# A backbone's first mixer on one core: three fp32r matmuls a slice become one plain fp32 matmul

## The chip, the core and the metric

One core of a Trainium2 chip runs the whole program. The metric is the device time of one execution in microseconds; the profile is one such execution, taken by the hardware profiler. TensorE (PE) multiplies, with its weight loads (PEld) beside the matmuls; VectorE (DVE), ScalarE (ACT) and GpSimd (POOL) work on elements; SyncE (SP) issues transfers.

## What is computed

Two layers over 512 latent and 256 context tokens of width 1024. The first layer's mixer, which the change is about, projects the modulated tokens by one matrix, does a retention in four heads and a short gated convolution beside it, and projects back:

```python
q_l, k_l, v_l, g_l, gb_l, gc_l, x_l = jnp.split(a_lat @ w_in, EV_SPLITS, axis=-1)
...
scores = jnp.einsum('bnihd,bnjhd->bnhij', qc, kc) * decay_in
inner = jnp.einsum('bnhij,bnjhe->bnihe', scores, vc)
...
y_ret = (head_rmsnorm(ret).reshape(b, t, RET_V_W) * jax.nn.silu(g.astype(jnp.float32))).astype(g.dtype)
y_conv = gb * short_conv(gc * xt, conv_w)
return jnp.concatenate([y_ret, y_conv], axis=-1) @ w_out
```

Each layer ends in a PEER expert block: a query product per token, the best 16 keys for each of 8 heads, and for each token 128 gathered pairs of expert rows. The second layer's mixer is windowed attention. Everything is fp32.

## The kernel before

The program runs in four stages with barriers between them: the modulation rows of layer 0 (`modulation_stage`), the first mixer (`mixer0_stage`), the trunk (`trunk_stage`: the expert blocks of both layers, with the second mixer woven in) and a final norm. In each stage every engine runs its own list of instructions, written out by hand, and waits on semaphores; no scheduler reorders anything.

`mixer0_stage` has 6 tiles of 128 tokens. VectorE scales a tile (L277), GpSimd adds the shift (L293), TensorE transposes it (L312) and the result `aT` (1024 channels by 768 tokens) is kept. The input product has 6 column blocks of 512, each in two halves j of the contraction (4 slices of 128 each). Blocks 0 to 2 are 18 token units: a slice of `aT` is loaded as weights and 512 columns of w stream by. Blocks 3 to 5 are 24 channel units: 128 columns of w are the weights and 384 tokens of `aT` stream by. The output product has 2 blocks of 6 token tiles, again with 8 slices and 512 columns.

fp32 values are split for this into a high fp32r part and the low rest. `aT` is split when it is taken from PSUM: ScalarE writes `m0_aT_high` (L323), VectorE subtracts it and writes `m0_aT_low` (L282). A weight half is loaded by SP into `m0_w_low_plain` (L344), ScalarE rounds it to `m0_w_high` (L350), VectorE writes the rest over the plain values (L355, `m0_w_low`); there are two buffers of each. `product` (L363) then runs three matmuls a slice: high by high, low by high, high by low. The trace leaves out buffer numbers, so m0_ names stand there as m_.

Between the two products lies the retention, a loop over 32 items (head, kind, key tile): scores (L701), the decay multiply on VectorE by a strip (L822), values (L711). The strips come from DRAM into the place of `aT_high`, which is free only when the input product is done, so SP loads them then (L531, L532). From the fourth item on, each item also holds one eighth of a modulation group of layer 1: SP loads 24 pieces of 1 MB (L98) into two buffers, behind 16 small loads of terms (L107, L110) that go into a weight buffer, and TensorE multiplies them (L92). The convolution runs on GpSimd meanwhile. The retention output is transposed (L734), split again (L622, L840) and multiplied with the output weights; `residual` (L377, L379) adds it to h.

SP's list is one queue: weight half j is issued when half j-2 has been used, and the loads for the trunk stand at its end.

Of the kernel before, what the change touches and what calls it, by code (L numbers as in the profile page):

```python
# [263 lines left out]
def norm_modulate(dve, S, tag, h, a, ss, rows, PS, pairs, aTh, aTl, wh, wl):  # L264
# [8 lines left out]
    for t in range(NT + 2):  # L273
        if t < NT:
            if t >= 2:
                dve.wait_ge(S(tag + "_aT_ps"), t - 1)
            dve.scalar_tensor_tensor(a[:, t % 2], h[:, t], ss[:, 3, t:t + 1], rows[:, kind(t), 1], ALU.mult, ALU.mult)\  # L277
                .then_inc(S(tag + "_scaled"), 1)
        if t >= 2:
            dve.wait_ge(S(tag + "_aT_high"), t - 1)  # L280
            tile = slice((t - 2) * P, (t - 1) * P)
            dve.tensor_tensor(aTl[:, :, tile], norm_banks(PS, pairs[t - 2]), aTh[:, :, tile].bitcast(F32), ALU.subtract  # L282
                              ).then_inc(S(tag + "_aT"), 1)
        if t == 2:
            split_low(dve, S, tag, wh, wl, 0)
    split_low(dve, S, tag, wh, wl, 1)
# [48 lines left out]
def twins(nc, ctx, name, shape):  # L335


    with nc.sbuf_tensor(name + "_plain", shape, F32) as plain:
        pass
    return plain, ctx.enter_context(nc.sbuf_tensor(name, shape, F32R))  # L340


def load_half(sp, S, tag, wl, src, j, cols):
    sp.dma_start(wl[0][:, j % 2], src.rearrange("(k p) n -> p k n", p=P)[:, (j % 2) * KH:(j % 2 + 1) * KH, cols]  # L344
                 ).then_inc(S(f"{tag}_w{j % 2}"), 16)


def split_high(act, S, tag, wh, wl, j):
    act.wait_ge(S(f"{tag}_w{j % 2}"), 16 * (j // 2 + 1))
    act.activation(wh[:, j % 2], wl[0][:, j % 2], ACT.Copy).then_inc(S(tag + "_w_high"), 1)  # L350
# [16 lines left out]
def residual(dve, S, tag, h, PS, rows, tmp, tiles, bank, between):  # L367
# [88 lines left out]
def mixer0_stage(nc, S, A, h, ident, silu, mod_d, strips_d, arena, rows, mix_in, mix_out):  # L456

    n_in = 6
    with ExitStack() as ctx:
        def sb(name, shape, dt=F32):  # L460
            return ctx.enter_context(nc.sbuf_tensor("m0_" + name, shape, dt))
        plain_high, aTh = twins(nc, ctx, "m0_aT_high", [P, KC, TOK])
        plain_low, aTl = twins(nc, ctx, "m0_aT_low", [P, KC, TOK])
        wh = sb("w_high", [P, 2, KH, HALF], F32R)
        wl = twins(nc, ctx, "m0_w_low", [P, 2, KH, HALF])
        v, v_low = twins(nc, ctx, "m0_v", [P, NT, HALF])
# [18 lines left out]
        strips = plain_high[:].rearrange("p k n -> p (k n)").rearrange("p (h n) -> p h n", h=RET_HEADS)  # L485
        yr = plain_low[:, 0:4].rearrange("p k n -> p (k n)").rearrange("p (t n) -> p t n", t=NT)
        yc = plain_low[:, 4:8]

        yrTl = v_low[:].rearrange("p t n -> p (t n)").rearrange("p (k n) -> p k n", k=4)
# [5 lines left out]
        terms = wl[0][:, 1].rearrange("p k n -> p (k n)").rearrange("p (g n) -> p g n", g=GROUPS + 1)  # L495
# [13 lines left out]
        def _(sp):  # L509
# [8 lines left out]
            load_rows(sp, S, mod_d, rows, 0, 0, "m0_rows", parts=slice(0, 2))  # L518
            for j in range(2 * (n_in + 2)):
                if j >= 2:  # L520

                    c = (j - 2) // 2
                    if j % 2 == 0:
                        sp.wait_ge(S("m0_w_used"), c + 1)
                    elif c < n_in:
                        sp.wait_ge(S("m0_proj"), NT * (c + 1) if c < 3 else n_tok + n_ch * (c - 2))
                    else:
                        sp.wait_ge(S("m0_out"), NT)
                if j == 2 * n_in + 1:

                    sp.dma_start(strips[:, 0], strips_d[:, 0]).then_inc(S("m0_strip0"), 16)  # L531
# [1454 lines left out]
```

## Time and profile before

| | us |
|---|---|
| median of 3 runs (lowest, highest) | 3959.76 (3954.98, 3969.98) |
| the profiled execution | 3956.97 |
| its span, from first to last instruction | 3955.1 |

| stretch of the span | us |
|---|---|
| modulation of layer 0 | 0 to 84 |
| first mixer: norm and first transposes | 84 to 106 |
| input product | 106 to 314 |
| retention | 314 to 427 |
| output product | 427 to 492 |
| trunk and final norm | 494 to 3955 |

A row of a timeline says when an instruction started, how long it took, its engine and line, what it wrote from what, and how long the engine had been idle before it and on whose account. PE rows overlap: a matmul is reported until its results are drained, so the distance between starts is what one costs in a dense stretch.

### The profile page before, as it was taken

Reading aid. Unit: us, or ns where it says so; the run is one execution under the profiler, and the core shown is the slowest. Engines: PE = TensorE matmul, PEld = TensorE weight load, DVE = VectorE, ACT = ScalarE, POOL = GpSimd, SP = SyncE. Lnnn points to the kernel's source line nnn. Section 1 sums busy time; section 2 is a strip of 40 time slices with the busy share of each in tenths; the row PEclk is TensorE's granted clock in tenths of the full one; section 3 lists DMA queues with packets and bytes.
Section 4 is the critical chain, followed back from the end, with each engine's and each line's share of the span. In section 5 each row is a group of like instructions: output and inputs, shape, how many; then the busy total and the mean of one; then the engine's idle time right before and its main releaser. Section 6 shows DMA issues by size and latency. Waiting matters only on the chain. (4 is left out here: it accounts for less than half of the span.)

```text
span 3955.1 us, 41286 instructions
## 1 busy us (share of the span) xinstructions
PE 2850.4 (72%) x14677; PEld 976.8 (25%) x14677; DVE 2573.2 (65%) x5990; ACT 1365.7 (35%) x3356; POOL 1593.4 (40%) x1439
## 2 busy tenths in 40 slices
PE   4999956667667666765977688678878866666665
PEld 0794611112112111111323133122423311111110
DVE  3313468885885786687477667757775786686444
ACT  2220123333334233233245345333635433233222
POOL 0205024444444444444344445444445444444332
PEclk6999968678678767867978798788878967766666
DMA  9427369999999999999999999999899999999998
GB/s 371 130 88 275 114 260 421 421 412 421 419 418 414 420 416 406 420 416 412 416 394 369 414 420 351 419 420 419 316 415 389 398 421 417 421 419 406 421 421 335
DMA packets 222862, 1488.84 MB, mean 376 GB/s; under 512 B 27296, under 2 KB 27344, under 8 KB 52032
## 3 DMA queue, kind: packets, MB, share of 16 engines
q0 software_dynamic: 187712, 1352.80, 83.8%
q1 hardware_dynamic: 34832, 133.30, 8.8%
q8 instruction: 115, 1.88, 0.2%
q14 instruction: 91, 0.75, 0.0%
q10 hardware_dynamic: 112, 0.11, 0.0%
HBM read 1480.77 MB, written 15.83 MB: 378 GB/s over the span
## 5 line engine op out<-in xcount | busy, mean ns | idle before, releaser
L1441 PE MATMUL peer_py<-peer_ring,peer_diag 64*64 64x512 f32 x10240 | 1825.1, 811 | 983.1 <-ACT peer_diag L1250 925.2
L1198 POOL DMA_INDIRECT peer_ring<-in_uv_dram,peer_idx x1280 | 1443.6, 1128 | 1920.1 <-PE peer_py L1441 1777.5
L1711 DVE CUSTOM_DVE_ANT_0 peer_ring<-peer_ring,peer_f 128x1024 f32<-128x1024 f32 x1280 | 1557.5, 1227 | 839.2 <-DMA peer_ring<-in_uv_dram,peer_idx 830.6
L1246 ACT ACTIVATE peer_diag<-peer_stack,peer_u 128x64 f32<-128x64 f32 x1280 | 443.8, 347 | 1942.1 <-DVE peer_u L1711 1940.7
L1441 PEld LDWEIGHTS peer_py<-peer_ring,peer_diag 64*64 64x64 f32 x10240 | 349.8, 163 | 2299.2 <-ACT peer_diag L1250 2046.8
L1250 ACT ACTIVATE peer_diag<-peer_diag,peer_gate 128x64 f32<-128x64 f32 x1280 | 445.0, 348 | 46.6
L1411 PE MATMUL peer_pb<-arena,peer_fT 128*128 128x512 f32 x320 | 181.6, 658 | 1.2 <-ACT peer_fT L1218 1.2
L355 DVE TENSOR_TENSOR m_w_low<-m_w_low_plain,m_w_high 128x2048 fp32r<-128x2048 f32 x16 | 37.4, 2337 | 170.8 <-ACT m_w_high L350 170.8
L1796 DVE CUSTOM_DVE_ANT_0 peer_mix_flat<-mix_ps,peer_mix_mask,peer_mix_sink 128x512 f32<-128x512 f32 (+1 forms) x64 | 52.2, 815 | 106.0 <-PE mix_ps L1525 97.8
L1711 DVE DVE_READ_ACCUMULATOR2_ANT peer_u<- 128x1 f32 x1280 | 104.5, 82 | 0.0
L1535 PE MATMUL mix_ps<-peer_mix_flat,peer_mix_v 128*64 128x128 f32 x576 | 97.3, 327 | 0.0
L363 PE MATMUL m_ps<-m_w_high,m_aT_high 128*128 128x512 f32 x240 | 94.8, 395 | 2.7 <-DVE m_v L840 1.7
L363 PE MATMUL m_ps<-m_w_low,m_aT_high 128*128 128x512 f32 x240 | 94.1, 392 | 0.0
L1535 PEld LDWEIGHTS mix_ps<-peer_mix_flat,peer_mix_v 128*64 128x64 f32 x576 | 79.0, 166 | 55.5 <-issue 55.5
L1246 ACT ACT_TABLE_LOAD x66 | 84.7, 1283 | 2.9 <-DVE peer_u L1711 1.8
L350 ACT ACTIVATE m_w_high<-m_w_low_plain 128x2048 fp32r<-128x2048 f32 x16 | 30.7, 1916 | 152.0 <-DMA m_w_low_plain<-in_ev_w_in_dram 104.6
L1411 PEld LDWEIGHTS peer_pb<-arena,peer_fT 128*128 128x128 f32 x320 | 50.4, 193 | 131.1 <-issue 131.1
L1301 ACT ACTIVATE peer_mix_flat<-mix_ps 128x512 f32<-128x512 f32 x64 | 38.0, 594 | 122.2 <-PE mix_ps L1535 67.9
L363 PE MATMUL m_ps<-m_w_high,m_aT_low 128*128 128x512 f32 x192 | 75.4, 393 | 0.0
L363 PE MATMUL m_ps<-m_aT_low,m_w_high 128*128 128x384 f32 x192 | 64.1, 334 | 0.0
L363 PE MATMUL m_ps<-m_aT_high,m_w_high 128*128 128x384 f32 x192 | 64.1, 334 | 0.0
L363 PE MATMUL m_ps<-m_aT_high,m_w_low 128*128 128x384 f32 x192 | 64.1, 334 | 0.0
(210 smaller groups left out, 2624.0 us busy)
## 6 DMA issues: line engine op xcount, KB each, us to landing
mod_rows_sb<-in_ada_w_dram SPq DMA_DIRECT2D x33, 1024.0 KB, 4.9
peer_ring<-in_uv_dram,peer_idx POOLq DMA_INDIRECT x1280, 13.0
arena<-in_ada_w_dram SPq DMA_DIRECT2D x15, 1024.0 KB, 16.1
m_w_low_plain<-in_ev_w_in_dram SPq DMA_DIRECT2D x12, 1024.0 KB, 5.4
mod_rows_sb<-mix_in SPq DMA_DIRECT2D x18, 512.0 KB, 8.8
peer_mix_w<-mix_in SPq DMA_DIRECT2D x18, 512.0 KB, 8.9
arena<-in_peer_wq_dram SPq DMA_DIRECT2D x2, 4096.0 KB, 26.4
mod_rows_sb<-mix_out SPq DMA_DIRECT2D x16, 512.0 KB, 9.4
```

What stands on the lines that cost most here:

```text
L350: act.activation(wh[:, j % 2], wl[0][:, j % 2], ACT.Copy).then_inc(S(tag + "_w_high"), 1)
L355: dve.tensor_tensor(wl[1][:, j % 2], wl[0][:, j % 2], wh[:, j % 2].bitcast(F32), ALU.subtract).then_inc(S(tag + "_w_low"), 1)
L363: ins = pe.matmul(out, l, r, start=j % 2 == 0 and kl == 0 and m == 0, stop=j % 2 == 1 and kl == KH - 1 and m == 2)
L1198: pool.indirect_dma_start(ring[:, n % RING], None, A["uv"], bass.IndirectOffsetOnAxis(idx[:, i % 2, hd, k:k + 1], 0)).then_inc(sem(f"lande ...
L1246: act.activation(diag[:, n % RING], stack[:], ACT.Gelu, scale=u[:, n % RING:n % RING + 1]).then_inc(sem("gelu"), 1)
L1250: act.activation(diag[:, n % RING], diag[:, n % RING], ACT.Copy, scale=gate[:, i % 2, hd, k:k + 1]).then_inc(sem("diag"), 1)
L1301: ins = act.activation(pT[:, 0:HALF], PM[:, 2], ACT.Copy)
L1411: ins = pe.matmul(PB[:, part], fT[:, k], wq[:, k, part * HALF:(part + 1) * HALF], start=k == 0, stop=k == KC - 1)
L1441: ins = pe.matmul(PY[strip(c), r], diag[strip(r), n % RING], ring[strip(r), n % RING, D + c * HALF:D + (c + 1) * HALF], start=s == 0, stop ...
L1535: ins = pe.matmul(out_half(i), v[:, t, 2 * c + x], pT[:, n * P:(n + 1) * P], start=n == 0, stop=n == len(tiles) - 1)
L1711: dve.tensor_tensor_reduce(x, x, f[:, i % 2], 1.0, 0.0, ALU.mult, ALU.add, u[:, n % RING:n % RING + 1]).then_inc(sem("dot"), 1)
L1796: dve.tensor_tensor_reduce(pr[:, i % PR, 0:CTX + n], both_keys(n), mask[:, 0:CTX + n], -SCALE, sink[:, 1, hd:hd + 1], ALU.add, ALU.min, st ...
```

## The change

The splits go. `aT`, the weights and v are kept in plain fp32, and `product` runs one matmul a slice. ScalarE copies `aT` from PSUM and nothing is subtracted; ScalarE's and VectorE's weight splits are gone (L350, L355), and so is the split of the convolution output (L626, L844). The weights have four half buffers, which TensorE waits for directly; the strips have a tile of their own, loaded behind the fifth half; after the input product the tile of `aT` holds the retention and convolution outputs, and the tile of the strips the transposed retention output. The terms of layer 1's modulation go into the fourth weight buffer, whose last half (j = 15) is loaded after them.

```diff
-def norm_evacuate(act, S, tag, PS, pairs, aTh, wh, wl):
+def norm_evacuate(act, S, tag, PS, pairs, aT):
 
     for t in range(NT):
         act.wait_ge(S(tag + "_aT_ps"), t + 1)
-        act.activation(aTh[:, :, t * P:(t + 1) * P], norm_banks(PS, pairs[t]), ACT.Copy).then_inc(S(tag + "_aT_high"), 1)
-        if t == 0:
-            split_high(act, S, tag, wh, wl, 0)
-    split_high(act, S, tag, wh, wl, 1)
...
+        act.activation(aT[:, :, t * P:(t + 1) * P], norm_banks(PS, pairs[t]), ACT.Copy).then_inc(S(tag + "_aT"), 1)
...
+W_BUFFERS = 4
+
+
+def load_half(sp, S, tag, w, src, j, cols):
+    sp.dma_start(w[:, j % W_BUFFERS], src.rearrange("(k p) n -> p k n", p=P)[:, (j % 2) * KH:(j % 2 + 1) * KH, cols]
+                 ).then_inc(S(f"{tag}_w{j % W_BUFFERS}"), 16)
+
+
+def wait_half(pe, S, tag, j):
+    pe.wait_ge(S(f"{tag}_w{j % W_BUFFERS}"), 16 * (j // W_BUFFERS + 1))
 
 
 def product(pe, out, x, y, j):
 
     for kl in range(KH):
-        (xh, xl), (yh, yl) = x(kl), y(kl)
-        for m, (l, r) in enumerate(((xh, yh), (xl, yh), (xh, yl))):
-            ins = pe.matmul(out, l, r, start=j % 2 == 0 and kl == 0 and m == 0, stop=j % 2 == 1 and kl == KH - 1 and m == 2)
+        ins = pe.matmul(out, x(kl), y(kl), start=j % 2 == 0 and kl == 0, stop=j % 2 == 1 and kl == KH - 1)
     return ins
...
-        plain_high, aTh = twins(nc, ctx, "m0_aT_high", [P, KC, TOK])
-        plain_low, aTl = twins(nc, ctx, "m0_aT_low", [P, KC, TOK])
-        wh = sb("w_high", [P, 2, KH, HALF], F32R)
-        wl = twins(nc, ctx, "m0_w_low", [P, 2, KH, HALF])
-        v, v_low = twins(nc, ctx, "m0_v", [P, NT, HALF])
+        aT = sb("aT", [P, KC, TOK])
+        decays = sb("decays", [P, KC, TOK])
+        w = sb("w", [P, W_BUFFERS, KH, HALF])
+        v = sb("v", [P, NT, HALF])
...
+            for j in range(2 * n_in + 3):
+                if j >= W_BUFFERS:
+                    used(j - W_BUFFERS)
+                load(j)
...
+                if j == W_BUFFERS:
+                    sp.dma_start(strips, strips_d).then_inc(S("m0_strips"), 16)
+            used(2 * n_in - 1)
+            load_group_terms(sp, A, 1, mod1_bias, mod1_gain, S("mod1_terms"))
+            sp.wait_ge(S("m0_a"), NT)
+            for n in range(GROUPS * KC):
+                if n >= 2:
+                    sp.wait_ge(S("mod1_mm"), n - 1)
+                load_piece(sp, A, 1, n // KC, n % KC, pieces[n % 2]).then_inc(S(f"mod1_piece{n % 2}"), 16)
+            sp.wait_ge(S("mod1_rows"), GROUPS)
+            load(2 * n_in + 3)
             load_peer()
...
             for j in range(4):
-                pe.wait_ge(S("m0_w_low"), 2 * n_in + j + 1)
+                wait_half(pe, S, T, 2 * n_in + j)
                 if j == 1:
-                    pe.wait_ge(S("m0_yT"), NT + 1)
+                    pe.wait_ge(S("m0_conv_out"), 4)
...
-                    dve.wait_ge(S("m0_strip0"), 16)
-                if i == CT + NT:
+                    dve.wait_ge(S("m0_proj"), n_tok + 3 * n_ch)
                     dve.wait_ge(S("m0_strips"), 16)
```

SP's queue in the first mixer before, from the modulation rows to the first terms (L344 are weight halves, L531 and L532 the strips, L107 and L110 the terms):

```order
L413 DMA mod_rows_sb<-mod_rows 128x2048 x2
L344 DMA m_w_low_plain<-in_ev_w_in_dram 128x4x512 x2
L545 DMA m_tables<-in_rope_cos_dram 128x4x64
L546 DMA m_tables<-in_rope_sin_dram 128x4x64
L547 DMA m_cw<-in_conv_wT_dram 128x4x3
L413 DMA mod_rows_sb<-mod_rows 128x1024 x2
L344 DMA m_w_low_plain<-in_ev_w_in_dram 128x4x512 x10
L344 DMA m_w_low_plain<-in_ev_w_out_dram 128x4x512
L531 DMA m_aT_high_plain<-decay_strips 128x1536
L532 DMA m_aT_high_plain<-decay_strips 128x4608
L107 DMA m_w_low_plain<-in_ada_b_dram 2x512 x3
```

The same place of SP's queue after (L324 are weight halves, L511 the strips):

```order
L383 DMA mod_rows_sb<-mod_rows 128x2048 x2
L324 DMA m_w<-in_ev_w_in_dram 128x4x512 x2
L506 DMA m_tables<-in_rope_cos_dram 128x4x64
L507 DMA m_tables<-in_rope_sin_dram 128x4x64
L508 DMA m_cw<-in_conv_wT_dram 128x4x3
L383 DMA mod_rows_sb<-mod_rows 128x1024 x2
L324 DMA m_w<-in_ev_w_in_dram 128x4x512 x3
L511 DMA m_decays<-decay_strips 128x6144
L324 DMA m_w<-in_ev_w_in_dram 128x4x512 x7
L324 DMA m_w<-in_ev_w_out_dram 128x4x512 x3
L107 DMA m_w<-in_ada_b_dram 2x512 x3
```

The strips moved from behind the input product to behind the fifth half, as one transfer, and three output halves in place of one stand ahead of the terms.

ScalarE's last instructions of the first mixer before, from the last head's norm on (L622 takes the transposed retention output, L350 splits output weights, L626 the convolution output):

```order
L619 ACTIVATE m_hs<-m_hs 128x4
L622 ACTIVATE m_aT_high<-m_ps 128x4x128 x6
L350 ACTIVATE m_w_high<-m_w_low_plain 128x2048
L626 ACTIVATE m_aT_high<-m_aT_low_plain 128x3072
L350 ACTIVATE m_w_high<-m_w_low_plain 128x2048 x2
```

The same place of ScalarE after:

```order
L580 ACTIVATE m_hs<-m_hs 128x4
L578 ACTIVATE m_sq<-m_ps 128x256
L580 ACTIVATE m_hs<-m_hs 128x2
L578 ACTIVATE m_sq<-m_ps 128x512
L580 ACTIVATE m_hs<-m_hs 128x4
L583 ACTIVATE m_decays<-m_ps 128x4x128 x6
```

The six copies are ScalarE's last work of the stage; TensorE waits for them and no longer for VectorE's subtraction behind each.

## Rows read from the trace of the kernel before

**Rows 1.** Page: costliest groups, count, busy us, mean ns, idle before and releaser.

```profile
L1711 DVE CUSTOM_DVE_ANT_0 peer_ring<-peer_ring,peer_f 128x1024 f32<-128x1024 f32 x1280 | 1557.5, 1227 | 839.2 <-DMA peer_ring<-in_uv_dram,peer_idx 830.6
...
L355 DVE TENSOR_TENSOR m_w_low<-m_w_low_plain,m_w_high 128x2048 fp32r<-128x2048 f32 x16 | 37.4, 2337 | 170.8 <-ACT m_w_high L350 170.8
```

**Rows 2.** Busy time by stretch; last three columns PEclk, DMA share, GB/s.

```profile
340.00:360.00 20.00, 18.30 (x112) 8.20 (x115) 10.60 (x18) 1.19 (x3) 19.29 (x13) 1.00 0.94 327
...
112.00:160.00 48.00, 48.00 (x221) 39.87 (x220) 22.29 (x33) 8.38 (x6) 10.04 (x12) 1.00 0.46 143
...
220.00:300.00 80.00, 80.00 (x464) 80.00 (x463) 11.46 (x5) 16.66 (x21) 1.66 (x3) 1.00 0.22 69
...
426.80:492.40 65.60, 65.58 (x288) 53.99 (x288) 24.99 (x26) 7.30 (x4) 0.00 (x0) 1.00 0.32 120
```

**Rows 3.** TensorE's waits, 105 to 500 us: total us, times, longest.

```profile
PE peer_pb L1403 <- DVE peer_f L1658: 6.3, 1, 6.3
...
PE m_ps L363 <- DVE m_v L840: 1.7, 1, 1.7
...
PE m_ps L363 <- DVE m_w_low L355: 0.2, 1, 0.2
```

**Rows 4.** Timeline: first and last row of forty fp32r triples, width 512.

```profile
126.25 0.39 PE L363 MATMUL m_ps<-m_w_high,m_aT_high 128*128 128x512 f32 x1
...
153.45 0.39 PE L363 MATMUL m_ps<-m_w_high,m_aT_high 128*128 128x512 f32 x1
```

**Rows 5.** Timeline: first and last row of 28 fp32r triples, width 384.

```profile
298.73 0.33 PE L363 MATMUL m_ps<-m_aT_low,m_w_high 128*128 128x384 f32 x1
...
313.29 0.34 PE L363 MATMUL m_ps<-m_aT_low,m_w_high 128*128 128x384 f32 x1
```

**Rows 6.** Timeline of the first query product: plain fp32, matmuls merged, loads single.

```profile
501.78 15.99 PE L1411 MATMUL peer_pb<-arena,peer_fT 128*128 128x512 f32 x32 [1.21 <-ACT peer_fT L1218]
...
507.75 0.19 PEld L1411 LDWEIGHTS peer_pb<-arena,peer_fT 128*128 128x128 f32 x1 [0.24 <-issue]
...
516.76 0.19 PEld L1411 LDWEIGHTS peer_pb<-arena,peer_fT 128*128 128x128 f32 x1 [0.24 <-issue]
```

**Rows 7.** Timeline from the input product's end into the retention.

```profile
313.66 0.34 SPq L531 DMA_DIRECT2D m_aT_high_plain<-decay_strips  x1
...
314.51 1.03 SPq L107 DMA_DIRECT2D m_w_low_plain<-in_ada_b_dram  x3
...
318.08 0.76 DVE L822 TENSOR_TENSOR m_a<-m_ps,m_aT_high_plain 128x256 f32<-128x256 f32 x2 [3.86 <-DMA m_aT_high_plain<-decay_strips]
...
319.70 25.72 SPq L98 DMA_DIRECT2D mod_rows_sb<-in_ada_w_dram  x7
...
328.36 1.89 PE L92 MATMUL m_ps<-mod_rows_sb,silu 128*2 128x512 f32 x8 [1.42 <-DMA mod_rows_sb<-in_ada_w_dram]
```

**Rows 8.** Transfers of 60 to 500 us: KB each, median us to landing.

```profile
mod_rows_sb<-in_ada_w_dram SPq DMA_DIRECT2D x24, 1024.0 KB, 4.8
m_w_low_plain<-in_ev_w_in_dram SPq DMA_DIRECT2D x12, 1024.0 KB, 5.4
...
m_aT_high_plain<-decay_strips SPq DMA_DIRECT2D x1, 2304.0 KB, 10.3
```

**Rows 9.** Busy time by stretch at the retention's start.

```profile
317.00:319.00 2.00, 0.44 (x2) 0.45 (x3) 0.76 (x2) 0.00 (x0) 2.00 (x1) 0.78 1.12 479
319.00:321.00 2.00, 2.00 (x6) 0.98 (x5) 0.00 (x0) 0.00 (x0) 1.92 (x2) 0.50 1.03 437
...
335.00:337.00 2.00, 2.00 (x12) 0.61 (x5) 0.21 (x1) 0.00 (x0) 1.92 (x3) 0.95 0.28 41
```

**Rows 10.** Timeline ahead of the output product.

```profile
423.49 2.31 ACT L622 ACTIVATE m_aT_high<-m_ps 128x512 fp32r<-128x512 f32 x4 [0.26 <-PE m_ps L734]
424.12 2.63 DVE L840 TENSOR_TENSOR m_v<-m_ps,m_aT_high 128x512 fp32r<-128x512 f32 x4 [0.16 <-ACT m_aT_high L622]
```

More of the change, by code:

```diff
@@ L261, in norm_squares, with norm_modulate @@
     act.activation(ss[:, 2], ss[:, 1], ACT.Sqrt).then_inc(S(tag + "_squares"), 1)
-def norm_modulate(dve, S, tag, h, a, ss, rows, PS, pairs, aTh, aTl, wh, wl):
+def norm_modulate(dve, S, tag, h, a, ss, rows):
     dve.wait_ge(S(tag + "_squares"), NT)
@@ L272, in norm_modulate @@
     dve.wait_ge(S(tag + "_rows"), 32)
[L273 to L278, printed above, removed]
-        if t >= 2:
[L280 to L286, printed above, removed]
+    for t in range(NT):
+        if t >= 2:
+            dve.wait_ge(S(tag + "_aT_ps"), t - 1)
+        dve.scalar_tensor_tensor(a[:, t % 2], h[:, t], ss[:, 3, t:t + 1], rows[:, kind(t), 1], ALU.mult, ALU.mult)\
+            .then_inc(S(tag + "_scaled"), 1)
 def norm_shift(pool, S, tag, a, rows):
@@ L332 @@
 KH = KC // 2
[L335 to L350, printed above, removed]
@@ L358, in product, with residual @@
 def product(pe, out, x, y, j):
     for kl in range(KH):
[L361 to L363 removed]
+        ins = pe.matmul(out, x(kl), y(kl), start=j % 2 == 0 and kl == 0, stop=j % 2 == 1 and kl == KH - 1)
     return ins
[L367 removed]
+def residual(dve, S, tag, h, PS, rows, tmp, tiles, bank):
@@ L483, in mixer0_stage @@
         PT = a[:].rearrange("p a (b n) -> p (a b) n", b=2)
[L485 to L489, printed above, removed]
+        strips = decays[:].rearrange("p k n -> p (k n)").rearrange("p (h n) -> p h n", h=RET_HEADS)
+        yr = aT[:, 0:4].rearrange("p k n -> p (k n)").rearrange("p (t n) -> p t n", t=NT)
+        yc = aT[:, 4:8]
+        yrT = decays[:, 0:4]
         T = "m0"
@@ L516, in load_peer, with used, load @@
                 load_ahead_for_peer(sp, S, A, mod_d, arena, 0)
[L518 to L531, printed above, removed]
-                    sp.dma_start(strips[:, 1:], strips_d[:, 1:]).then_inc(S("m0_strips"), 16)
-                    load_group_terms(sp, A, 1, mod1_bias, mod1_gain, S("mod1_terms"))
-                    sp.wait_ge(S("m0_a"), NT)
-                    for n in range(GROUPS * KC):
-                        if n >= 2:
-                            sp.wait_ge(S("mod1_mm"), n - 1)
-                        load_piece(sp, A, 1, n // KC, n % KC, pieces[n % 2]).then_inc(S(f"mod1_piece{n % 2}"), 16)
-                    sp.wait_ge(S("mod1_rows"), GROUPS)
+            def used(j):
+                c = j // 2
+                if j % 2 == 0:
+                    sp.wait_ge(S("m0_w_used"), c + 1)
+                else:
+                    sp.wait_ge(S("m0_proj"), NT * (c + 1) if c < 3 else n_tok + n_ch * (c - 2))
+            def load(j):
                 n = j // 2
@@ L542, in _ @@
                 c = (n if n < n_in else n - n_in) * HALF
-                load_half(sp, S, T, wl, src, j, slice(c, c + HALF))
+                load_half(sp, S, T, w, src, j, slice(c, c + HALF))
+            load_rows(sp, S, mod_d, rows, 0, 0, "m0_rows", parts=slice(0, 2))
+            for j in range(2 * n_in + 3):
+                if j >= W_BUFFERS:
+                    used(j - W_BUFFERS)
+                load(j)
                 if j == 1:
@@ L758, in _ @@
         def _(dve):
-            norm_modulate(dve, S, T, h, a, ss, rows, PS, norm_pairs, aTh, aTl, wh, wl)
-            split_low(dve, S, T, wh, wl, 2)
+            norm_modulate(dve, S, T, h, a, ss, rows)
             dve.wait_ge(S("m0_tabs"), 80)
@@ L771, in _ @@
                     dve.sem_inc(S("m0_qk"), 1)
-            for j in range(3, 2 * n_in + 1):
-                split_low(dve, S, T, wh, wl, j)
             for i in range(n_ch):
@@ L836, in _ @@
             head_norm(RET_HEADS - 1, 1)
-            for t in range(NT):
-                dve.wait_ge(S("m0_yT_high"), t + 1)
-                tile = slice(t * P, (t + 1) * P)
-                dve.tensor_tensor(yrTl[:, :, tile], PS[:, yT_bank[t]].rearrange("p (b n) -> p b n", b=4), aTh[:, 0:4, tile].bitcast(F32),
-                                  ALU.subtract).then_inc(S("m0_yT"), 1)
-            split_low(dve, S, T, wh, wl, 2 * n_in + 1)
-            dve.wait_ge(S("m0_yT_high"), NT + 1)
-            dve.tensor_tensor(aTl[:, 4:8], yc, aTh[:, 4:8].bitcast(F32), ALU.subtract).then_inc(S("m0_yT"), 1)
-            split_low(dve, S, T, wh, wl, 2 * n_in + 2)
             dve.wait_ge(S("m0_P"), len(items))
             dve.wait_ge(S("m0_pv"), len(items))
-            residual(dve, S, T, h, PS, rows, PT, list(range(NT)), lambda n: n % 8, lambda: split_low(dve, S, T, wh, wl, 2 * n_in + 3))
+            residual(dve, S, T, h, PS, rows, PT, list(range(NT)), lambda n: n % 8)
 TS = NH * TOPK
```

43 lines of the change are left out of this document (10 added, 33 removed).

## The prediction

> **What bounds the kernel now.** I read the busy time by stretch first, then TensorE's waits, then single rows. The first mixer runs from about 84 to 494 us; behind it lies the trunk (to 3955 us), which gathers expert rows and whose largest VectorE group waits for exactly those gathers [rows 1]. The change touches no line of the trunk, so the question is how much later or earlier the trunk starts.
>
> Inside the mixer TensorE is the limit. It is busy 48.00 of 48 us in 112 to 160, 80.00 of 80 in 220 to 300, and 65.58 of 65.60 in the output product, all at granted clock 1.00 (2.4 GHz) [rows 2]. From 105 to 500 us its waits for the operands of the products are small: 0.2 us for the first split weight half and 1.7 us for the last split of the transposed retention output; the longest wait there, 6.3 us, is the trunk's first, and the others belong to the retention between the two products [rows 3]. VectorE spends 37.4 us on the low parts of the weights, mostly waiting for ScalarE's high parts [rows 1], but TensorE hardly ever waits for either. So the splits lie under its stream, and taking them away pays almost nothing; what counts is how long TensorE streams.
>
> **The products, part by part.** Before, a product of one 128-row slice is three fp32r rows; after, it is one plain fp32 matmul.
>
> A triple of width 512: forty triples start between 126.25 and 153.45 us, so one takes 27.20 / 40 = 0.680 us, 0.2267 a row [rows 4]. A triple of width 384: the row of 298.73 and that of 313.29 are 28 triples apart, 14.56 / 28 = 0.520 us, 0.1733 a row [rows 5].
>
> Plain fp32 of the same shape (128x128 against 128x512) is in the trunk's first query product. There 16 matmuls of the program show as 32 rows, two for each [rows 6]. At full clock its weight loads start at 507.75 and at 516.76 us with 20 between them: 9.01 / 21 = 0.429 us a row, 0.858 us a matmul [rows 6]. The engine's own row, 592 ns, is no pitch, because neighbours overlap.
>
> For width 384 plain fp32 has no dense row here. Below: in proportion, 0.429 x 384 / 512 = 0.3218 us a row, 0.6436 a matmul. Above: the two fp32r pitches differ by 0.0533 us for 128 columns, so 384 columns stream in 0.160 and 0.0133 us of a row doesn't shrink with the width; a plain row with two such streams and that fixed part takes 0.3333, a matmul 0.6667. I take 0.6436, since at 512 the plain row (0.429 against 2 x 0.2133) shows almost none of the fixed part.
>
> The counts: in the input product 18 token units x 8 slices = 144 of width 512, and 24 channel units x 8 = 192 of width 384; in the output product 12 x 8 = 96 of width 512.
> - tokens: 144 x (0.858 - 0.680) = +25.6 us
> - channels: 192 x (0.6436 - 0.520) = +23.7 us (+28.1 by the upper bound)
> - output: 96 x 0.178 = +17.1 us
>
> All of it is on the path, since TensorE has no free time in these stretches. Sum +66.4 us.
>
> The Trainium skill, "FP8 and Floating Point Precision", section "TensorE Precision Notes", says that true fp32 takes four passes through the array. By a pure count of passes against the three rows of before, the ratio would be 4/3; the rows above give 0.858 / 0.680 = 1.26. It is rival 4 below.
>
> **What it gives back.** (1) The first product no longer waits for a split: -0.2 us [rows 3]. The rest of the start stays, because the third tile comes from GpSimd's shift, and neither that nor the transposes change.
>
> (2) The retention's start. TensorE ends the input product at 313.63 [rows 5]; VectorE's first decay multiply waits for the first strip until 318.08, 3.86 us [rows 7]. Afterwards the strips have long landed: SP issues them behind the fifth half, well over 150 us ahead of need, and a transfer of that size took 10.3 us [rows 8]. But removing this wait doesn't shift the stage by 3.86 us, because the next thing is late: the fourth item of the loop holds the first modulation piece, which starts at 328.36, 14.7 us after the product's end [rows 7]. SP issues that piece at 319.70 [rows 7]: 0.85 us for the two strip transfers, 5.2 us for the sixteen small loads of terms, which stay. The piece then takes 8.66 us because 3 MB of strips are ahead of it; alone such a 1 MB load lands in 4.8 to 5.4 us at the median [rows 8], two together a little later. So the piece comes 0.85 us earlier plus some 1.7 to 3.7 us: 2.5 to 4.5 us. TensorE has then done its three first items and waits some 4 us, so its clock should fall as now (it goes from 1.00 to 0.50 between 317 and 319, behind a wait of 3 us, and is back at 335 to 337 [rows 9]). Should it stay up, TensorE's work from 328.36 to about 335, now at the half clock, takes half as long, 3.2 us less. Between -2.5 and -7.7 us I take -4, near the first. From there on the items go at TensorE's pace (18.30 of 20 us busy in 340 to 360 [rows 2]), and nothing in them changes.
>
> (3) Before the output product TensorE waits for VectorE's six subtractions, which end at 426.75; ScalarE's last copy of a transposed tile ends at 425.80 [rows 10]. Now the copy is enough: -1.0 us. The weight halves for it lie in three buffers from before the retention; the fourth is loaded behind the last modulation row, which hardly moves against the output product, and is needed 60 us later.
>
> (4) The new waits cost nothing. A half now has 4 buffers: load j waits until half j-4 is used. With a half taking some 20 us, the fifth load is issued 60 us ahead of its use and lands in 5.4 us at the median, the strips behind it in 10.3 [rows 8]. If that cover went, each late half would cost its landing, 5 us. The strips share the transfer engines with GpSimd's relaying of weights (DMA share 0.46 in that stretch [rows 2]), which nobody reads before the trunk. The trunk's query weights are now loaded before the output product, where they were loaded under it; hidden both times.
>
> Sum: +66.4 - 0.2 - 4 - 1 = +61 us. The ends: 66.4 - 0.2 - 7.7 - 1.3 = +57 and 66.4 + 4.4 - 2.5 - 0.5 = +68. The profiled execution took 3956.97 us, so 4018 (4014 to 4025) in its terms; the median of the runs is 2.8 us higher, so 4021. I say 4020.
>
> **Rivals.**
> 1. Weight loads set the pace, and fewer of them make it faster. In 220 to 300 us the loads are busy 80.00 of 80 us [rows 2], and the change takes three loads a slice to two. If they set the pace, a row keeps 0.1733 or 0.2267 us: 192 x 0.1733 = -33.3 and 240 x 0.2267 = -54.4, with the 5 us above 3957 - 93 = 3864, +2.8 = 3867. It decides where a plain row's stream is shorter than its load. Against it: the plain loads last 0.19 us and stand idle for 0.24 us before the next, at a pitch of 0.429 [rows 6]. 2%. If it held for the channel units alone: -33.3 + 42.7 - 5 = +4, 3964, no change: 1%.
> The Trainium skill, "Perfetto Trace Analysis", section "Identifying the Most-Contended Engine", has TensorE's headroom judged by the busy share of weight loads and not by that of matmuls. By that the channel stretch would be bound by loads.
> 2. Width 384 costs as much as 512: 192 x (0.858 - 0.520) = +64.9 in place of 23.7, 4061. Nothing in the trace speaks for it but the lack of a row. 3%.
> 3. Denser fp32 lowers the granted clock, say to 0.85 over some 340 us of products: +60, 4080. For it: the clock does stand at 0.50 for 7 us of busy plain fp32 behind 319 [rows 9]. Against it: plain fp32 at 1.00 in 340 to 360 [rows 2], and the unchanged pitch of the query product [rows 6]. 3%.
> 4. A plain matmul costs 4/3 of a triple, 0.907: one third of 144 x 0.68 + 192 x 0.52 + 96 x 0.68 = 263 us is +87.7, less 5: 4042. The row of 0.429 speaks against it. 2%.
> 5. The change doesn't do what it says, in that halves or strips come late after all: each 5 to 10 us, some of twelve halves, 4050 or so. The counts of (4) speak against it. 2%.
>
> **How the numbers follow.** My forecast has 87%. A measurement tells about 0.5% (20 us) from no change. Faster by over that: 2%. Within: 1%. Slower: 97%. The range takes the ends of the sum on the median, 4017 to 4028, and the scatter of single runs, 3955 to 3970: 4011 to 4033. It leaves out the rivals, 13%.
>
> **What would show it.** In the profile after: plain rows with a pitch of 0.429 and 0.322 us, two for each matmul; the input product some 49 us longer and without gaps; weight loads no longer fully busy in the channel units; the first modulation some 10 to 12 us behind the product's end in place of 14.7; the output product 82 us long in place of 65.6; trunk unchanged in length. Wrong would be a pitch for 384 far from 0.322, a granted clock under 1.00 in the products, or waits for weight halves.

## The result, and the profile after

The changed kernel takes 4018.10 us (median; 4012.96 to 4018.54) against 3958.28 us of before (3954.98 to 3969.98): a ratio of 1.0139, 95% interval 1.0127 to 1.0151, so slower by 1.4%. The forecast was 4020 in 4011 to 4033. The profiled execution has a span of 4016.0 us, 60.9 more than before; the sum of the prediction was +61. By stages, each from the start of its first TensorE row to the next stage's (the product's end is 0.84 us, the idle time of that row, ahead of the first scores):

| us | before | after | difference | forecast |
|---|---|---|---|---|
| start of the input product | 105.90 | 105.45 | -0.45 | -0.2 |
| input product | 207.73 | 256.45 | +48.72 | +49.3 |
| its end to the last transposes | 107.00 | 104.19 | -2.81 | -4 |
| last transposes to the output product | 6.17 | 5.25 | -0.92 | -1.0 |
| output product to the trunk's first row | 71.84 | 88.93 | +17.09 | +17.1 |
| trunk to the end of the span | 3456.46 | 3455.73 | -0.73 | 0 |

**The products.** The page of after has the two forms of the input product as groups: matmul rows and their count, then busy us and mean ns, then idle time ahead and its cause. (The first group also holds 96 rows of the output product.)

```profile
L335 PE MATMUL m_ps<-m_w,m_aT 128*128 128x512 f32 x384 | 167.2, 596 | 0.8 <-issue 0.8
...
L335 PE MATMUL m_ps<-m_aT,m_w 128*128 128x384 f32 x384 | 124.0, 486 | 0.0
```

The second line is the 192 channel matmuls as 384 rows without a gap: 124.0 / 384 = 0.323 us a row, where the prediction took 0.3218 in proportion to the width and kept 0.3333 as the upper bound. Of width 512 the weight loads of the output product give the pitch (timeline of after, first and last of 26 loads):

```profile
480.46 0.19 PEld L335 LDWEIGHTS m_ps<-m_w,m_decays 128*128 128x128 f32 x1 [0.24 <-issue]
...
491.19 0.19 PEld L335 LDWEIGHTS m_ps<-m_w,m_decays 128*128 128x128 f32 x1 [0.24 <-issue]
```

10.73 / 25 = 0.429 us, the pitch of the trunk's query product [rows 6].

Of the +48.72 the channel rows, from 213.60 us in before and from 237.90 in after to the product's end, have 24.0 (forecast +23.7) and the token part has 24.7 (forecast +25.6). The token part begins at 1.2 GHz in both kernels, for some 4.0 us in before (granted clock 0.67 over its first 6 us) and some 2.4 in after (0.80). Half of that is lost, so at full speed the product would take some 205.7 and 255.2 us by this estimate: +49.5, and the forecast was +49.3. In e8 below, the same program as after with the clock at 1.00 from the first row on, it takes 255.26.

Busy time by stretch (PE, PEld, DVE, ACT, POOL, then PEclk, DMA share, GB/s) shows how the loads now stand:

```profile
240.00:340.00 100.00, 100.00 (x311) 58.92 (x311) 0.00 (x0) 7.86 (x16) 0.00 (x0) 1.00 0.16 52
...
480.00:500.00 20.00, 20.00 (x48) 8.93 (x47) 2.24 (x4) 0.00 (x0) 0.00 (x0) 1.00 0.00 1
```

Matmuls fill both stretches at granted clock 1.00, and the loads, 80.00 of 80 us before [rows 2], are busy for 58.92 of 100. VectorE is idle in the first stretch, and no time comes of it. TensorE's waits of 105 to 570 us (total, times, longest), beside [rows 3]:

```profile
PE m_ps L92 <- DMA mod_rows_sb<-in_ada_w_dram: 6.2, 8, 3.0
PE m_ps L689 <- DVE m_aT L754: 3.2, 1, 3.2
PE m_ps L666 <- DVE m_a L772: 1.8, 2, 1.6
...
PE m_ps L335 <- ACT m_decays L583: 0.7, 1, 0.7
```

The view has no row for a weight half: TensorE waited for none.

**The retention's start.** Timeline of after, beside [rows 7] (start, us, engine and line, idle time ahead and its releaser):

```profile
361.93 0.90 SPq L107 DMA_DIRECT2D m_w<-in_ada_b_dram  x3
...
363.55 0.76 DVE L772 TENSOR_TENSOR m_a<-m_ps,m_decays 128x256 f32<-128x256 f32 x2 [1.06 <-PE m_ps L656]
...
366.72 0.84 SPq L98 DMA_DIRECT2D mod_rows_sb<-in_ada_w_dram  x2
...
371.53 1.04 PE L92 MATMUL m_ps<-mod_rows_sb,silu 128*2 128x512 f32 x4 [2.96 <-DMA mod_rows_sb<-in_ada_w_dram]
```

The decay multiply waits for its scores and no longer for a strip. The first piece is issued 4.8 us behind the product's end (6.1 before) and used 4.8 us later (8.7 before): 9.6 us in all, where before took 14.7 and the forecast said 10 to 12. That is 5.1 us earlier, yet the last transposes come only 2.8 us earlier. The clock took back the rest. By stretch, after:

```profile
369.00:371.00 2.00, 0.00 (x0) 0.00 (x0) 0.00 (x0) 0.00 (x0) 1.90 (x2) 0.92 0.99 414
371.00:373.00 2.00, 1.47 (x8) 0.11 (x8) 0.00 (x0) 0.00 (x0) 1.92 (x3) 0.50 1.02 434
...
383.00:385.00 2.00, 2.00 (x11) 0.40 (x10) 0.00 (x0) 0.00 (x0) 1.92 (x3) 0.66 0.20 82
385.00:387.00 2.00, 2.00 (x14) 1.08 (x16) 0.69 (x1) 0.00 (x0) 1.92 (x2) 1.00 0.61 119
```

It fell in the pause ahead of the first piece, as forecast, but it was back only at about 384.4. TensorE's timeline of after shows what ran at 1.2 GHz (a piece takes 1.89 us then, 1.04 at 2.4 GHz):

```profile
371.53 1.89 PE L92 MATMUL m_ps<-mod_rows_sb,silu 128*2 128x512 f32 x8 [2.96 <-DMA mod_rows_sb<-in_ada_w_dram]
...
377.35 1.89 PE L92 MATMUL m_ps<-mod_rows_sb,silu 128*2 128x512 f32 x8
...
383.18 1.59 PE L92 MATMUL m_ps<-mod_rows_sb,silu 128*2 128x512 f32 x8
384.70 1.12 PE L656 MATMUL m_ps<-arena 64*128 64x512 f32 x2
```

The same view of before, behind the first piece at 328.36 [rows 7]:

```profile
334.18 1.52 PE L92 MATMUL m_ps<-mod_rows_sb,silu 128*2 128x512 f32 x8
335.63 0.69 PE L701 MATMUL m_ps<-arena 64*128 64x512 f32 x1
```

Before, the clock came back in the second piece, 6.9 us behind the start of the first (to 335.2, from the 0.95 of 335 to 337 in [rows 9]); after, in the third, 12.9 us behind it. Six more microseconds at half speed are 3 us of time: 5.1 - 3 = 2.1 estimated, 2.8 measured. Counted from its fall, by the same rows and [rows 9], the clock did not stay low longer: 17.1 us in before (318.1 to 335.2), 13.7 in after (370.7 to 384.4). But in before 10.2 of them lay ahead of the first piece, where TensorE still had to wait 1.42 us for it [rows 7]; in after 0.8 did.

**Ahead of the output product.** Timeline of after, then of before:

```profile
466.09 4.50 PE L689 MATMUL m_ps<-ident,m_aT 128*128 128x128 f32 x24 [3.23 <-DVE m_aT L754]
...
469.69 1.59 ACT L583 ACTIVATE m_decays<-m_ps 128x512 f32<-128x512 f32 x3 [0.26 <-PE m_ps L689]
...
471.34 1.55 PE L335 MATMUL m_ps<-m_w,m_decays 128*128 128x512 f32 x3 [0.74 <-ACT m_decays L583]
```

```profile
420.63 4.44 PE L734 MATMUL m_ps<-ident,m_aT_low_plain 128*128 128x128 f32 x24 [3.22 <-DVE m_aT_low_plain L803]
426.80 0.50 PE L363 MATMUL m_ps<-m_w_high,m_aT_high 128*128 128x512 f32 x1 [1.74 <-DVE m_v L840]
```

The wait behind the copies is 0.74 us in place of 1.74: the term of -1.0.

### The profile page after: what moved, and what is told of

It is laid out like the page before. It is cut to its first block and busy times, and to the rows that moved or that the text cites. A ratio compares the mean times of both kernels' runs of the same rounds, so it can differ in the third digit from the quotient of the medians.

```text
span 4016.0 us, 40375 instructions
## 1 busy us (share of the span) xinstructions
PE 2906.7 (72%) x14245; PEld 901.1 (22%) x14245; DVE 2520.3 (63%) x5961; ACT 1335.2 (33%) x3339; POOL 1592.8 (40%) x1439
## 5 line engine op out<-in xcount | busy, mean ns | idle before, releaser
L335 PE MATMUL m_ps<-m_w,m_aT 128*128 128x512 f32 x384 | 167.2, 596 | 0.8 <-issue 0.8
L335 PE MATMUL m_ps<-m_aT,m_w 128*128 128x384 f32 x384 | 124.0, 486 | 0.0
L335 PEld LDWEIGHTS m_ps<-m_w,m_aT 128*128 128x128 f32 x384 | 73.1, 192 | 91.2 <-issue 91.2
L335 PEld LDWEIGHTS m_ps<-m_aT,m_w 128*128 128x128 f32 x384 | 73.0, 190 | 51.1 <-issue 0.5
L1603 DVE MAX8 peer_top<-peer_scores 128x8 f32<-128x128 f32 x160 | 46.2, 289 | 25.2 <-ACT peer_scores L1175 25.1
L535 POOL TENSOR_SCALAR m_aT<-arena,m_cw 128x768 f32<-128x768 f32 x4 | 8.8, 2204 | 133.2 <-DVE arena L731 133.2
L1627 DVE TENSOR_TENSOR peer_hot<-peer_hot,peer_topf 128x512 f32<-128x512 f32 x80 | 55.9, 699 | 2.7
```

The costliest lines, as they stand in the source:

```text
L335: ins = pe.matmul(out, x(kl), y(kl), start=j % 2 == 0 and kl == 0, stop=j % 2 == 1 and kl == KH - 1)
L1603: link(dve.max(out[:, 0:8], values))
L1627: link(dve.tensor_tensor(hot[:], hot[:], topf[:].rearrange("p c (o m) -> p c o m", o=1).broadcast_to([P, 2, TOPK, TOPK]), ALU.mult))
```

## The experiments

### 1. The product alone

`e1_plain_product_only` is the kernel before with the new arithmetic only. All splits and the late strips stay; the low parts are left out of the product.

```diff
-        for m, (l, r) in enumerate(((xh, yh), (xl, yh), (xh, yl))):
-            ins = pe.matmul(out, l, r, start=j % 2 == 0 and kl == 0 and m == 0, stop=j % 2 == 1 and kl == KH - 1 and m == 2)
+        ins = pe.matmul(out, xh.bitcast(F32), yh.bitcast(F32), start=j % 2 == 0 and kl == 0, stop=j % 2 == 1 and kl == KH - 1)
```

> The kernel before with one edit: each slice is one plain fp32 matmul of the two high parts; every split, load and wait stays as it was (the low parts are left out of the product). Stream theory: input product +49, output product +17, the retention between them unchanged, so +66 us against before, 4024, some 5 to 6 us above the changed kernel. Rival, that the removed splits or the four buffers make up part of the +60: it would come out below the changed kernel, 4018 or less; rival, that the other edits cost time and the product little: under 4000.

Measured: 4029.90 us (4025.44 to 4032.06), ratio 1.0174 [1.0158, 1.0191]. The input product takes 257.16 us and the output product 88.93, so +49.4 and +17.1: the product accounts for the whole rise, with every split still running under it. After, without the splits, takes 256.45 us for the input product. The 0.7 us between them is the start at half speed (granted clock 0.69 over e1's first 6 us, some 3.7 us at half speed and 1.9 lost): without it e1 would take some 255.3 by the same estimate, and after 255.2. A stretch of its channel units has the same picture as after:

```profile
260.00:300.00 40.00, 40.00 (x125) 23.57 (x125) 4.58 (x2) 7.53 (x10) 0.00 (x0) 1.00 0.16 53
```

The total is 6 us over the expectation. Five of them lie in the retention: 112.03 us from the product's end to the last transposes in place of 107.0. Part 4 takes that up.

### 2. Do weight loads set the pace?

Both kernels, with each channel matmul of 384 columns cut into two of 192: twice the loads, the same columns. First the changed kernel (`e5_after_two_loads`); the edit in before (`e6_before_two_loads`) is the same inside the loop over the three operand pairs.

```diff
+        n = 3 * P // parts
+        for p in range(parts):
+            ins = pe.matmul(out[:, p * n:(p + 1) * n], l, r[:, p * n:(p + 1) * n], start=first and p == 0, stop=last, skip_group_check=True)
...
```

> The changed kernel with each matmul of the channel units cut into two of 192 columns: the same columns, twice the weight loads (768 rows instead of 384). Stream theory: a row takes half of 0.3226 plus almost nothing, 0.162 us, 124.6 us in all against 123.9: +1 us, 4019. Load theory: if a load of 0.19 us sets the pace once the stream is shorter than it, 768 x 0.19 = 146 us: +22 us, 4040.

> The kernel before with each fp32r matmul of the channel units cut into two of 192 columns: the same columns, 1152 loads instead of 576. Stream theory: a row takes 0.080 us of stream and the fixed 0.0133, 107.5 us in all against 99.8: +8 us, 3966. Load theory, that the loads (busy 80.00 of 80 us) set the pitch of 0.1733: each row keeps it, 199.6 us, +100 us, 4058. A pitch between is the price of a load in a dense stretch.

Measured: e5 4022.11 us (4013.12 to 4027.54), ratio 1.0159 [1.0142, 1.0176]; its first scores start at 364.66 where after has 362.74, of which 0.1 us is a later start, so doubling the loads cost the input product 1.8 us. e6 3988.01 us (3986.39 to 3997.48), ratio 1.0076 [1.0059, 1.0093]; scores at 342.16 against 314.47, +27.7 us. A stretch of channel units in e5, then in e6:

```profile
240.00:320.00 80.00, 80.00 (x494) 80.00 (x494) 0.00 (x0) 7.21 (x15) 0.00 (x0) 1.00 0.16 53
```

```profile
240.00:320.00 80.00, 80.00 (x719) 80.00 (x718) 9.17 (x4) 14.43 (x20) 0.00 (x0) 1.00 0.13 41
```

In e5 the loads are "busy" 80.00 of 80 us, and a row of 192 columns has a pitch of 80 / 494 = 0.162, half that of 384. The busy share went from 59% to 100%, and the price was under 2%. In e6 a row of 192 has 80 / 719 = 0.1113 us, where the row of 384 had 0.1733 [rows 5]: less than the 0.19 us that its load is reported to last. So in before, too, loads at 80.00 of 80 were not the limit; had they been, two rows would take 0.347 and not 0.223. But the stream alone, by the line through the pitches of 512 and 384 (0.0133 + 0.160 x 192 / 384 = 0.0933), doesn't explain 0.1113 either: rows this short pay about 0.018 us more. A load can thus take no more than 0.1113 us of a dense stream; whether it takes that much, or another cost of short rows is added, no run shows. Rival 1 falls, and of the two expectations for e6 neither number holds (+8 and +100 against +27.7).

By the Trainium skill, "Perfetto Trace Analysis", section "Identifying the Most-Contended Engine", TensorE's headroom is read from the busy share of weight loads, beside the share of its peak rate that the matmuls use. The first of the two misleads here: the share of loads stood at 59% in after, where matmuls filled 100.00 of 100 us and left no room, and went to 100% in e5 for 1.8 us; here the measurement decides against that share.

### 3. Strips and pieces, late and ahead

`e2_strips_late` is the changed kernel with the strips issued behind the input product again, as one transfer; `e7_strips_late_two` uses the two transfers and two waits of before, which undoes that part cleanly. The edit of e7:

```diff
-                if j == W_BUFFERS:
-                    sp.dma_start(strips, strips_d).then_inc(S("m0_strips"), 16)
             used(2 * n_in - 1)
+            sp.dma_start(strips[:, 0], strips_d[:, 0]).then_inc(S("m0_strip0"), 16)
+            sp.dma_start(strips[:, 1:], strips_d[:, 1:]).then_inc(S("m0_strips"), 16)
...
+                    dve.wait_ge(S("m0_strip0"), 16)
+                if i == CT + NT:
                     dve.wait_ge(S("m0_strips"), 16)
```

> The changed kernel with the strips loaded behind the input product again, as one transfer. Theory: the first modulation starts 14 to 15 us behind the product's end instead of 9.6, and the retention up to its last transposes lasts 107 us instead of 104.2: +3 us, 4021. Rival, that the strip wait was worth its whole 3.9 us: +4; rival, that it was worth nothing because the next wait hides it: 0. The trace decides between these, the times are too coarse.

> The changed kernel, but the decay strips are loaded behind the input product again, in the two transfers of before (the first head's, then the other three), and VectorE waits for the first and then for the second as before. Nothing else changes. Theory (the strips ahead of need gave the retention's start only what is left of a late first modulation piece): the first decay multiply waits again, by some 4 us; the first modulation piece starts some 14.7 us behind the product's end, as before, in place of 9.6; the time from the product's end to the last transposes is 107 us as before in place of 104.2, so the whole is 4021, +3 on the changed kernel. Rival (the strips' early load also costs the input product or the trunk something, or the order of two transfers against one explains nothing): like the earlier kernel with one late transfer, 112 us in the retention and 4027.

Measured: e2 4027.49 us (4023.79 to 4030.92), ratio 1.0170 [1.0154, 1.0187]; e7 4027.23 us (4024.99 to 4029.86), ratio 1.0168 [1.0138, 1.0198]. In e2 VectorE's first multiply waits for all 3 MB:

```profile
371.35 0.76 DVE L771 TENSOR_TENSOR m_a<-m_ps,m_decays 128x256 f32<-128x256 f32 x2 [9.54 <-DMA m_decays<-decay_strips]
```

which is why it says little on the change. In e7 the start of the retention is that of before:

```profile
367.08 0.76 DVE L774 TENSOR_TENSOR m_a<-m_ps,m_decays 128x256 f32<-128x256 f32 x2 [3.80 <-DMA m_decays<-decay_strips]
...
377.70 1.04 PE L92 MATMUL m_ps<-mod_rows_sb,silu 128*2 128x512 f32 x4 [1.76 <-DMA mod_rows_sb<-in_ada_w_dram]
```

The wait of 3.80 us is back, and the first piece comes 15.0 us behind the product's end (362.69), as the theory has it. But the retention takes 111.9 us and not 107, and the total is that of the rival. Where the 4.9 us lie, part 4 shows.

`e3_pieces_ahead` is the changed kernel with the first two modulation pieces loaded ahead too, behind the fifth half, so that TensorE needn't pause for them.

```diff
                 if j == W_BUFFERS:
+                    sp.wait_ge(S("m0_a"), NT)
+                    for n in range(2):
+                        load_piece(sp, A, 1, 0, n, pieces[n]).then_inc(S(f"mod1_piece{n}"), 16)
                     sp.dma_start(strips, strips_d).then_inc(S("m0_strips"), 16)
...
+            for n in range(2, GROUPS * KC):
+                sp.wait_ge(S("mod1_mm"), n - 1)
                 load_piece(sp, A, 1, n // KC, n % KC, pieces[n % 2]).then_inc(S(f"mod1_piece{n % 2}"), 16)
```

> The changed kernel with the first two modulation pieces loaded ahead too, beside the strips (their place is free since the norm). Theory: the wait of 3.0 us ahead of the first modulation goes, TensorE's clock stays at 1.00 over the retention's start, where it now stands at the half for 12.7 us of work (6.3 us lost): -9 us, 4009. Rival, that the clock falls there whatever the wait, because of the kind of work: only -3 us, 4015. Rival, that the third piece is then what comes late: nothing.

Measured: 4012.92 us (4010.56 to 4016.17), ratio 1.0133 [1.0116, 1.0149], 5 us under after and not 9. The first piece starts without a wait and at full speed,

```profile
369.45 1.04 PE L92 MATMUL m_ps<-mod_rows_sb,silu 128*2 128x512 f32 x8
```

6.6 us behind the product's end (362.84), and the granted clock is 1.00 throughout the start. So the theory holds there; the 4 us were lost late in the retention (98.9 us in place of 95).

`e4_before_ahead` is the kernel before, splits and all, with the part of the strips that the first three items need in a small tile of its own and the first two pieces loaded ahead.

```diff
+        first = sb("first", [P, 7 * P])
...
+                if j == 4:
+                    sp.wait_ge(S("m0_a"), NT)
+                    for m in range(2):
+                        load_piece(sp, A, 1, 0, m, pieces[m]).then_inc(S(f"mod1_piece{m}"), 16)
+                    sp.dma_start(first[:, 0:3 * P], strips_d[:, 0, 2 * P:5 * P]).then_inc(S("m0_first"), 16)
+                    sp.dma_start(first[:, 3 * P:], strips_d[:, 0, SL + P:SL + SC]).then_inc(S("m0_first"), 16)
...
+                strip = first[:, x:x + nq] if i < 3 else strips[:, hd, x:x + nq]
```

> The kernel before, splits and all, with what the first three decay multiplies need of the strips (896 columns) and the first two modulation pieces loaded ahead; the strips follow late as before. Theory: the first modulation starts some 6.5 us behind the product's end instead of 14.7 and the clock stays up, so the retention up to its last transposes takes 95 to 96 us instead of 107: -11 us, 3947. Rival, that 3 MB of late strips hold up the third and fourth piece and the clock falls there: -4 us, 3954.

Measured: 3952.89 us (3947.24 to 3960.79), ratio 0.9983 [0.9974, 0.9993]: faster than both kernels, than before by 0.2%. The first piece starts 6.6 us behind the product's end (313.54), but TensorE waits for the third, which is issued behind the strips that are still loaded late:

```profile
320.11 1.04 PE L92 MATMUL m_ps<-mod_rows_sb,silu 128*2 128x512 f32 x8
...
328.47 1.89 PE L92 MATMUL m_ps<-mod_rows_sb,silu 128*2 128x512 f32 x8 [2.06 <-DMA mod_rows_sb<-in_ada_w_dram]
```

The clock falls there instead, 0.74 on average in this stretch:

```profile
323.50:333.50 10.00, 7.93 (x33) 3.08 (x26) 2.16 (x5) 0.20 (x1) 9.71 (x7) 0.74 0.73 259
```

Of the 11 us expected, 6.6 came (retention 100.4 us): the rival, that late strips hold up later pieces, holds in part (it said 4).

### 4. The late fall of the clock

In e1, e2, e3 and e7 the retention was some 4 to 5 us longer than expected, and in each the granted clock was low where the modulation's last rows are finished, 85 to 110 us behind the product's end. To see whether that belongs to a kernel or to an execution, e1, e3, e7, before and after were profiled once more, unchanged.

> The changed kernel as it is, once more, for its clock late in the retention. Theory (the fall of the granted clock in the last 30 us of the retention, seen where the modulation's rows end in three kernels and not in the changed one, hangs on the kernel's own order of waits and repeats from one execution to the next): clock 1.00 until some 100 us behind the input product's end and 0.83 on average behind it, retention 104 us. Rival (it varies from one execution to the next): a fall to about 0.58 to 0.67 for 10 us and 107 to 112 us.

> The kernel before with one plain fp32 matmul of the high parts in the products (the low parts left out) and all splits in place, once more, for its clock late in the retention. Theory (the late fall repeats): clock near 0.58 for 10 us some 100 us behind the product's end, retention 112 us. Rival (it varies): clock 1.00 there, retention 107 us.

> The changed kernel with the first two modulation pieces loaded ahead, once more, for its clock late in the retention. Theory (the late fall repeats): clock about 0.67 for 10 us some 90 us behind the product's end, retention 99 us. Rival (it varies): clock 1.00 there, retention 95 us.

> The kernel before as it is, once more, for its retention. Theory A (the plain product itself makes the retention behind it longer, through the clock, by some 3 to 5 us; with the splits and late strips it takes 107 us each time): 107 us from the product's end to the last transposes, no clock below 0.80 over 10 us late in the retention. Theory B (the late fall of the clock comes in any of these kernels, by chance of the execution): 107 to 112 us.

> The changed kernel with the strips behind the input product in two transfers, once more, for its retention. Theory A (plain product ahead of late strips): 110 to 112 us. Theory B (chance of the execution): 107 us, without a late fall of the clock.

From the product's end to the last transposes:

| kernel | first execution | the repeat | total of the repeat |
|---|---|---|---|
| before | 107.0 | 112.1 (e11) | 3966.73 |
| after | 104.2 | 104.0 (e8) | 4014.74 |
| plain product only | 112.0 | 109.6 (e9) | 4030.41 |
| strips late, two transfers | 111.9 | 111.4 (e12) | 4020.22 |
| pieces ahead | 98.9 | 95.0 (e10) | 4008.95 |

e3's stretches of low clock, then the same place of its repeat e10:

```profile
442.84:452.84 10.00, 8.42 (x38) 5.29 (x38) 7.96 (x15) 0.20 (x1) 2.00 (x4) 0.90 0.37 118
452.84:462.84 10.00, 6.78 (x26) 4.86 (x26) 2.85 (x8) 0.80 (x2) 0.00 (x0) 0.67 0.85 316
```

```profile
441.83:451.83 10.00, 8.42 (x40) 4.77 (x39) 7.68 (x16) 0.20 (x1) 2.00 (x4) 1.00 0.46 156
451.83:461.83 10.00, 6.19 (x40) 5.76 (x39) 2.71 (x8) 4.02 (x8) 0.00 (x0) 0.83 0.99 394
```

One program, once with the full fall and once with only the short one at the end that every profile has: 3.9 us apart, and without the full fall e10 hits the 95 us that the theory gave. Before does the same. What TensorE did ahead of the place is alike: VectorE finishes the modulation's last group (L121, L126), the decay multiply is late, and TensorE waits for it. Before, then its repeat e11:

```profile
411.01 1.16 PE L711 MATMUL m_ps<-m_v_plain,m_a 128*128 128x128 f32 x8 [1.58 <-DVE m_a L822]
```

```profile
412.33 2.05 PE L711 MATMUL m_ps<-m_v_plain,m_a 128*128 128x128 f32 x8 [1.58 <-DVE m_a L822]
```

and the clock over that pause, in the two:

```profile
409.63:411.63 2.00, 0.62 (x5) 0.62 (x6) 1.60 (x4) 0.11 (x1) 1.23 (x3) 1.00 0.16 20
411.63:413.63 2.00, 2.00 (x10) 1.06 (x10) 1.75 (x5) 0.09 (x1) 0.76 (x2) 1.00 0.90 328
...
421.63:423.63 2.00, 2.00 (x11) 2.00 (x10) 1.06 (x2) 1.34 (x3) 0.00 (x0) 0.50 0.00 0
```

```profile
410.62:412.62 2.00, 0.42 (x2) 0.29 (x2) 1.73 (x4) 0.00 (x0) 0.91 (x2) 0.94 0.05 6
412.62:414.62 2.00, 2.00 (x9) 1.78 (x9) 1.54 (x5) 0.20 (x1) 1.10 (x3) 0.50 0.86 267
420.62:422.62 2.00, 2.00 (x11) 2.00 (x11) 0.50 (x1) 0.00 (x0) 0.00 (x0) 0.50 0.03 8
```

The same pause of 1.58 us, of the same cause, is followed by 2.4 GHz in one execution and by 10 us at 1.2 GHz in the other. (The 0.50 of before at 421.63 is the short fall, behind the pause of 3.22 us ahead of the last transposes.) From the row behind the pause to the last transposes before takes 9.62 us (to 420.63) and e11 14.35 (to 426.68): 4.7 us for the fall alone. The wait of 1.58 us stands in every other profile too. So the theory that the fall belongs to a kernel's own order is wrong: one program runs with it and without it. It costs 4 to 5 us, which is what e1, e3 and e7 had over their expectations in the retention. Where their chips are on record, the two profiles of a pair come from different chips (e1 and e9, e3 and e10, e7 and e12), so whether the chip or the single execution decides is not shown; on the chip of e9, e6 and e7 had the fall. (e9 has no full fall and is still 2.6 us over: at the retention's start its clock came back 12.7 us behind the first piece, in e1, the same program, 8.3.) The Trainium skill, "TensorE: Matmul & The Clock Gate", section "What's actually happening", says of a kernel's start that the same kernel runs different numbers of matmuls at the low clock from one run to the next. These pairs agree in kind, behind a pause within the kernel.

Open: with the strips late (before, e1, e2, e6, e7 and the repeats) the full fall came in six of eight profiles, with them ahead (after, e3, e5 and the repeats) in one of five; e4, which has parts of both, shows none. Whether the early strips make it rarer, these few profiles don't settle. In time they were worth more than 3 us: the retention took 104.0 to 104.2 us in the two profiles of after's program and 111.4 to 111.9 in the two of e7's, and the five totals of the one (4012.96 to 4018.54) lie under the five of the other (4020.22 to 4029.86). Of these 7 us in the retention 4 to 5 are the full late fall, which both profiles of e7's program have and neither of after's.

The trunk is the other scatter: from its first row to the end it took 3456.5 and 3458.7 us in the two profiles of before, 3458.8 and 3452.7 in those of e7, on the same code. Differences of a few us in a total can't be put down to an edit without the stages.

## Why the prediction was right, and where it was off

- **What bounds it**: right. TensorE's stream sets the time of both products; e1 has the rise with the splits in place, and VectorE's 37 us of low parts cost the input product nothing that its rows show.
- **The three product terms**: 25.6 + 23.7 = 49.3 against 24.7 + 24.0 = 48.7, and 17.1 against 17.1. The sum took full speed for all rows; the 0.6 us that are missing are the first rows at 1.2 GHz, 4.0 us of them in before and 2.4 in after. The row of another stage with the same operand shapes [rows 6] was the right price. The bound for 384 columns was read from the right end: 0.323, not 0.333.
- **(1) and (3)**: -0.2 came as -0.45, -1.0 as -0.92.
- **(2) is the step that was off.** Its first half, that the next thing behind the removed wait is the first piece and that this comes 2.5 to 4.5 us earlier, was right in kind and too small: 5.1 us. Of this 1.25 us came from the earlier issue, where 0.85 stood, and 3.85 from the piece itself, where 1.7 to 3.7 stood: it was in use 4.8 us behind its issue, the time of a lone load [rows 8], and not "a little later". Its second half took for granted that the low clock would cost as much behind the first piece as before. The clock came back 12.9 us behind it, not 6.9, as it fell later, and took some 3 us back. Two misses of opposite sign left -2.8 where -4 stood. That -2.8 also rests on a profile of before without the full late fall; between the repeats, e11 and e8, the same stage differs by 8.1 us. e10, where pieces ahead keep the clock up, gives the price of that fall and pause together: 95.0 against 104.2 us.
- **(4)**: right. No wait for a half, and the strips are there.
- **Rivals.** 1 falls with e5 and e6. 2 falls: 124.0 us of channel rows, not 192 x 0.858 = 165. 3 falls: granted clock 1.00 in both products, but for the input product's first microseconds, which run at half speed in before too. 4 falls: a matmul is 1.26 of a triple at 512 and 0.646 / 0.520 = 1.24 at 384, not 4/3. The four passes for true fp32 of the Trainium skill, "FP8 and Floating Point Precision", section "TensorE Precision Notes", set against three fp32r rows give the direction here and not the time. 5 falls: no late half, no late strip.
- **Not foreseen**: the full late fall of the clock. It wasn't in the profile of before, and it is worth as much as the terms (1) to (3) together.
- **Luck**: +61 against 60.9 is closer than the terms are. The misses of 0.6 and 1.2 us above have opposite signs, the trunk gave 0.7 that no edit accounts for, and one more profile of each program (e11 and e8) puts the spans at 3964.9 and 4012.9, 48.0 apart. The medians differ by 59.8.

## What to carry to other kernels

Price a matmul of another type by the pitch of a dense row of the same shapes elsewhere in the same program, and ask what runs under what before counting removed work as a gain: here 16 splits of weights ran under the matmuls at no cost, and two plain rows a slice took 1.26 times as long as three fp32r rows. Where a wait is removed, follow it to the next late thing, and count the clock with it: here TensorE at half speed behind a pause took back almost half of what the earlier start gave. Before a few microseconds are put down to an edit, profile both kernels twice.

## What the runs showed that was not expected

A weight load that is reported as 0.19 us long, on an engine that is reported as fully busy, didn't hold TensorE to 0.19 us a row: plain rows of 192 columns came every 0.162 us and fp32r rows every 0.111. The clock fell behind a pause of 1.58 us in some executions and not in others of the same program, for 4 to 5 us each. And removing a wait moved a fall of the clock from time that TensorE had to wait through anyway onto its path: low for 13.7 us in place of 17.1, it cost more.
